# A fifth pair of seven half products in the front stage, and two gate tiles fewer in the paged steps

**Profile.** How to read it: one execution, slowest core, us unless ns; L and a number is a source line. 1 busy time by engine, 2 the same in 40 slices (tenths; PEclk the granted TensorE clock), 3 DMA queues, 4 the chain that set the end, 5 groups by cost and what they waited for, 6 DMA issues and landing times.

```text
span 852.9 us, 15840 instructions
## 1 busy us (share of the span) xinstructions
PE 844.0 (99%) x5453; PEld 768.0 (90%) x5453; DVE 657.0 (77%) x1044; ACT 499.0 (59%) x829; POOL 148.4 (17%) x213
## 2 busy tenths in 40 slices
PE   9999999999999999999999999999999999999996
PEld 9999999988998999999999999888887788888885
DVE  6998885788538769888888866967679889464777
ACT  7577443634433557776766755577787546363446
POOL 0000001463100122333333340000001012111123
PEclk9999999999999999999999999999999999999999
DMA  9526317544666487788888755424047685979586
GB/s 345 199 86 237 108 52 275 173 131 148 213 259 238 158 274 244 255 278 270 265 260 259 227 179 198 170 82 152 20 149 276 152 239 102 268 199 280 110 152 222
DMA packets 64879, 168.57 MB, mean 198 GB/s; under 512 B 9672, under 2 KB 27657, under 8 KB 62808
## 3 DMA queue, kind: packets, MB, share of 16 engines
q1 hardware_dynamic: 52672, 126.46, 43.0%
q0 software_dynamic: 10752, 33.56, 17.2%
q10 hardware_dynamic: 1376, 7.54, 2.5%
HBM read 156.14 MB, written 11.50 MB: 197 GB/s over the span
## 4 chain that ended last, share of the span: by engine, by line
PE 99%; ACT 0%; issue 0%; DVE 0%; POOL 0%; ACTq 0%; DVEq 0%; POOLq 0%
PE front_acc L94 9%; PE front_acc L96 9%; PE front_acc L95 9%; PE z L94 8%; PE z L96 7%; PE z L95 7%; PE pa_s L94 4%; PE pa_s L96 4%; PE pa_s L95 4%; PE pa_qk L96 3%; PE pa_qk L95 3%; PE pa_qk L94 3%; PE ps_o L1773 2%; PE ps_o L1774 2%; PE ps_s L1727 2%; PE pa_t L96 2%
## 5 line engine op out<-in xcount | busy, mean ns | idle before, releaser
L94 PE MATMUL z<-x_hi,w_hi 128*128 128x288 f32 x480 | 142.7, 297 | 0.0
L96 PE MATMUL z<-x_hi,w_lo 128*128 128x288 f32 x480 | 141.3, 294 | 0.0
L95 PE MATMUL z<-x_lo,w_hi 128*128 128x288 f32 x480 | 141.3, 294 | 0.0
L214 ACT ACTIVATE w_hi<-w_raw 128x1024 fp32r<-128x1024 f32 (+2 forms) x52 | 54.5, 1048 | 88.1 <-PE z L96 39.2
L1322 POOL DMA_DIRECT2D v_raw<-in_cache x128 | 69.0, 539 | 163.3 <-issue 161.7
L2352 ACT ACTIVATE o_hi<-o_raw 128x1024 fp32r<-128x1024 f32 x50 | 52.9, 1060 | 69.8 <-PE pa_s L3326 33.1
L94 PEld LDWEIGHTS z<-x_hi,w_hi 128*128 128x128 f32 x480 | 90.1, 188 | 2.7 <-issue 1.1
L221 DVE TENSOR_TENSOR w_lo<-w_raw,w_hi 128x1024 fp32r<-128x1024 f32 (+2 forms) x52 | 67.3, 1294 | 31.7 <-ACT w_hi L214 31.4
L95 PEld LDWEIGHTS z<-x_lo,w_hi 128*128 128x128 f32 x480 | 90.1, 188 | 1.7 <-issue 0.2
L96 PEld LDWEIGHTS z<-x_hi,w_lo 128*128 128x128 f32 x480 | 90.0, 188 | 0.0
L2606 DVE TENSOR_TENSOR o_lo<-o_raw,o_hi 128x1024 fp32r<-128x1024 f32 x50 | 60.9, 1221 | 33.9 <-ACT o_hi L2352 33.8
(11 more groups left out here) (628 smaller groups left out, 2530.5 us busy)
## 6 DMA issues: line engine op xcount, KB each, us to landing
k_raw<-in_cache SPq DMA_DIRECT2D x128, 192.0 KB, 3.4
w_raw<-in_w_feat SPq DMA_DIRECT2D x40, 512.0 KB, 4.7
v_raw<-in_cache POOLq DMA_DIRECT2D x128, 128.0 KB, 3.5
o_raw<-in_w_out POOLq DMA_DIRECT2D x30, 512.0 KB, 8.4
o_raw<-in_w_out SPq DMA_DIRECT2D x20, 512.0 KB, 8.7
w_raw<-in_w_mem_kv SPq DMA_DIRECT2D x16, 512.0 KB, 3.4
mix<-gate_spill SPq DMA_DIRECT2D x4, 1152.0 KB, 10.7
x_row<-in_x ACTq DMA_DIRECT2D x4, 1024.0 KB, 4.7
```

What stands on the lines that cost most here:

```text
L94: pe.matmul(out, a[0], b[0], start=start, stop=False, skip_group_check=onto)
L95: pe.matmul(out, a[0], b[1], start=False, stop=False, skip_group_check=onto)
L96: return pe.matmul(out, a[1], b[0], start=False, stop=stop, skip_group_check=onto)
L214: act.activation(hi_slot(s, u)[:, lo:w], s.wraw[:, raw_slot(u), lo:w], ACT.Copy).then_inc(s.w_hi, 1)
```

**Old kernel.**

- median of three runs: 854.45 us (854.42 to 854.62)
- profiled execution: 854.57 us, span 852.9 us
- PE busy: 844.0 us, 99%
- DVE busy: 657.0 us, 77%
- ACT busy: 499.0 us, 59%
- the chain that ended last: PE 99%
- DMA: 168.57 MB, mean 198 GB/s

**Computes.**

```python
def project(x, pos, attn_norm, w_in, q_a_norm, w_q_b, kv_a_norm, w_k_b):
    h = rms_norm(x, attn_norm)
    z = jnp.einsum('btd,de->bte', h, w_in)          # 576 tokens x 2048 -> Q_RANK.. | u | qm | gate
    q_a, ckv, krope, u, qm, gate = jnp.split(z, SPLIT_POINTS, axis=-1)
...
# sample group: 8 sequences, 16 pages of 128 cached tokens each
ck = jnp.concatenate([cache_ckv[layer, pages].reshape(-1, KV_RANK).astype(ck_new.dtype), ck_new], axis=0)
kr = jnp.concatenate([cache_krope[layer, pages].reshape(-1, QK_ROPE_DIM).astype(kr_new.dtype), kr_new], axis=0)
s = jnp.einsum('bthr,bsr->bhts', q_lat, ck) + jnp.einsum('bthe,bse->bhts', q_rope, kr)
p = softmax(where(mask, s, -inf));  o_lat = jnp.einsum('bhts,bsr->bthr', p, ck)
...
mix = jnp.concatenate([mla_out, pool_out, cross_out], axis=-1) * jax.nn.silu(gate)
x + jnp.einsum('bte,ed->btd', mix, w_out)
```

**Patch.** Two gate tiles leave the middle stage and are made in the front as a fifth pair. The middle then has 13 tiles, and `LONG`, the steps with a second part, shrinks from ten steps to two. The two tiles of gates stay in their own buffer until they are scaled, put through the sigmoid and stored. Loads that need the buffers of the pairs (pool weights, state, tables, memory tokens) come later by seven half products, and the last u tile gets a buffer of its own.

```diff
-PGATE, GATE, QM = range(0, 4), range(5, 17), (4, 17, 18, 19)
-FEATS, FRONT = 20, 5
+PGATE, GATE, QM = range(0, 4), range(5, 15), (4, 15, 16, 17)
+FEATS, FRONT = 18, 5
...
-RING_FREE = (23, 25, 27, 28)
+RING_FREE = (29, 32, 34, 35)
...
-PAIRS, TERMS = 4, 7
+PAIRS, TERMS = 5, 7
 PRODUCTS = PAIRS * TERMS
+OWN_READY = 4 * PAIRS
...
+PAIR_TILE = (0, 1)
+GATE_TILE = list(range(8, 12)) + list(range(2, 8)) + list(range(12, 16))
...
-            sp.wait_ge(s.st_used, 22)
+            load_units(sp, a, s, 8, 9)
+            sp.wait_ge(s.st_used, 30)
             sp.dma_start(wpr[:], a["w_pool_t"]).then_inc(wp_in, 16)
-            load_units(sp, a, s, 8, 9)
-            sp.wait_ge(s.st_used, 24)
+            sp.wait_ge(s.st_used, 31)
             mem_chunk(0)
...
-            load_units(sp, a, s, 10, 12)
+            sp.wait_ge(st_add, OWN_READY + 1)
+            load_units(sp, a, s, 11, 12)
+            sp.wait_ge(s.st_used, PRODUCTS)
             for dst, src in ((cos[:], a["cos_t"]), (sin[:], a["sin_t"]),
...
+                if u == 16:
+                    for i in range(2):
+                        sp.wait_ge(st_add, OWN_READY + 2 + i)
+                        sp.dma_start(s.spill[PAIR_TILE[i]], own_gates[:, i, :]).then_inc(out, 16)
...
+                if j in (5, 6):
+                    act.wait_ge(st_add, OWN_READY + j - 5)
+                    act.activation(bend(6 - j), own_gates[:, j - 5, :], ACT.Sigmoid).then_inc(st_cp, 1)
...
+                    if n_ == PAIRS - 1:
+                        dve.wait_ge(st_add, OWN_READY - 1)
+                        dve.tensor_tensor(own_gates[:, 0, :], s.wraw[:, RING_SLOT[3], 0:T], rbf, ALU.mult).then_inc(st_add, 1)
+                elif i == 6 and n_ == PAIRS - 1:
+                    dve.tensor_tensor(own_gates[:, 1, 0:TH], B, rbc[:, 0, :], ALU.mult)
+                    dve.tensor_tensor(own_gates[:, 1, TH:T], c22, rbc[:, 1, :], ALU.mult).then_inc(st_add, 1)
...
+                if j in (6, 7):
+                    dve.wait_ge(st_cp, 3 * PAIRS + j - 5)
+                    v = own_gates[:, j - 6, :]
+                    dve.tensor_tensor(v, v, bend(7 - j), ALU.mult).then_inc(st_add, 1)
...
-LONG = (*range(2, 29, 3), STEPS - 1)
+LONG = (14, STEPS - 1)
 assert QPARTS + STEPS + len(LONG) == PARTS
```

More of the change, by code:

```diff
@@ L60 @@
 RING_SLOT = (3, 0, 2, 1)
-RING_FREE = (23, 25, 27, 28)
+RING_FREE = (29, 32, 34, 35)
 TAKEN = KV_UNITS + AHEAD
-PAIRS, TERMS = 4, 7
+PAIRS, TERMS = 5, 7
 PRODUCTS = PAIRS * TERMS
+OWN_READY = 4 * PAIRS
 LOADS = "abcd"
 def roles():
-    at = [dict(zip("cdabXYZW", (4, 5, 7, 6, 0, 1, 2, 3)))]
+    at = [dict(zip("cdabXYZW", (6, 4, 5, 7, 0, 1, 2, 3)))]
     for _ in range(PAIRS - 1):
@@ L79 @@
 TERM_ROLE = "abYXcZd"
-GATE_TILE = list(range(8, 12)) + list(range(0, 8)) + list(range(12, 16))
+PAIR_TILE = (0, 1)
+GATE_TILE = list(range(8, 12)) + list(range(2, 8)) + list(range(12, 16))
 GT = 3
@@ L195, in hi_slot @@
     if u >= FIRST:
-        return high(s, u % SPL)
-    return high(s, u % HI if u < TAKEN else (u + 1) % HI)
+        return high(s, (u + 1) % SPL)
+    if u < TAKEN:
+        return high(s, u % HI)
+    return high(s, ((u if u < FIRST - 2 else 2 * FIRST - 3 - u) + 2) % HI)
 def hi_free(eng, s, u):
@@ L203, in hi_free @@
         return
-    before = u - (HI if u < FIRST + SPL else SPL)
+    before = u - {FIRST - 2: HI - 1, FIRST - 1: HI + 1}.get(u, HI if u < FIRST + SPL else SPL)
     if before >= 0:
@@ L289, in front_stage @@
         mhi = at("mem_hi", [P, KD, MT], F32R)
+        own_gates = at("gate_pair", [P, 2, T])
         at.at = th_at + 2 * 4 * 8 * TH
-        tails = place(nc, at.at, "tails", [P, 2, GR * P])
+        tails = place(nc, at.at + 4 * 2 * GR * P, "tails", [P, 2, GR * P])
         memkv, gt = at("memkv", [P, 2, 2 * MW]), at("gates_front", [P, GR - 1, T])
@@ L299, in front_stage @@
         s0, s1 = s.windows[:, 0, :], s.windows[:, 1, :]
+        u_late = s.u_late[:]
         x_row, x_diag = s.x_row, s.x_diag
@@ L378, in target @@
                 return s.zq[:, 2 * n + i, TH * half:TH * half + TH]
+            if n == PAIRS - 1:
+                at_ = TH * (2 * i + half - i)
+                return s.wraw[:, RING_SLOT[3], at_:at_ + TH]
+            if n == 3 and i == 1:
+                return u_late[:, TH * half:TH * half + TH]
             return U(2 * (n - 2) + i)[:, UPAD + TH * half:UPAD + TH * half + TH]
@@ L454, in _ @@
                 sp.dma_start(dst, src).then_inc(tab, 16)
-            load_units(sp, a, s, 9, 10)
+            load_units(sp, a, s, 9, 11)
             mem_chunk(2)
             mem_chunk(3)
-            load_units(sp, a, s, 10, 12)
+            sp.wait_ge(st_add, OWN_READY + 1)
+            load_units(sp, a, s, 11, 12)
+            sp.wait_ge(s.st_used, PRODUCTS)
             for dst, src in ((cos[:], a["cos_t"]), (sin[:], a["sin_t"]),
@@ L486, in _ @@
             sp.dma_start(a["o_mv"].rearrange("(i p) c -> p i c", p=P), memkv[:, :, MW:2 * MW]).then_inc(s.stored[0], 16)
-            sp.wait_ge(out, 16 * (6 + DB))
+            sp.wait_ge(out, 16 * (8 + DB))
             for i in range(GT):
@@ L506, in _ @@
             pool.wait_ge(st_in, 16)
-            pool.wait_ge(s.st_used, 26)
+            pool.wait_ge(s.st_used, 33)
             def close_gate(g):
@@ L524, in _ @@
                     pool.wait_ge(diff, g)
+                    pool.wait_ge(u_ready, 3 * GR)
                 cur, nxt, other = U(g), s0, s1
@@ L588, in ring_hi @@
                     if k == 0:
-                        act.wait_ge(s.st_used, 26)
+                        act.wait_ge(s.st_used, 33)
                         act.wait_ge(gx_in, 16)
@@ L663, in _ @@
                     act.activation(rx[:, 6, :], rx[:, 5, :], ACT.Sqrt).then_inc(root, 1)
-                if step == 26:
-                    act.wait_ge(s.st_used, 26)
+                if step == 33:
+                    act.wait_ge(s.st_used, 33)
                     load_row(TT)
             for j in range(AHEAD + HI, FIRST + 2 - KV_UNITS):
+                if j in (5, 6):
+                    act.wait_ge(st_add, OWN_READY + j - 5)
+                    act.activation(bend(6 - j), own_gates[:, j - 5, :], ACT.Sigmoid).then_inc(st_cp, 1)
                 if j == 5:
@@ L684, in _ @@
                     act.wait_ge(z_out, g + 1)
+                    if g < 2:
+                        act.wait_ge(st_add, OWN_READY + 3 - g)
                     if g >= 2:
@@ L690, in _ @@
                     act.wait_ge(m_chain, 6)
-                    act.wait_ge(out, 16 * (6 + DB))
+                    act.wait_ge(out, 16 * (8 + DB))
                     for i in range(2):
@@ L787, in finish_u @@
                 dve.wait_ge(st_add, 4 * (g // 2 + 3))
-                dve.tensor_tensor(us[:, g, :], v[:, UPAD + SEQ:UPAD + T], rbf[:, SEQ:T], ALU.mult).then_inc(u_ready, 1)
-                dve.tensor_tensor(v[:, UPAD:UPAD + SEQ], v[:, UPAD:UPAD + SEQ], rbf[:, 0:SEQ], ALU.mult).then_inc(u_ready, 1)
+                if g == GR - 1:
+                    dve.wait_ge(s.st_used, PRODUCTS)
+                made = u_late if g == GR - 1 else v[:, UPAD:UPAD + T]
+                dve.tensor_tensor(us[:, g, :], made[:, SEQ:T], rbf[:, SEQ:T], ALU.mult).then_inc(u_ready, 1)
+                dve.tensor_tensor(v[:, UPAD:UPAD + SEQ], made[:, 0:SEQ], rbf[:, 0:SEQ], ALU.mult).then_inc(u_ready, 1)
                 dve.wait_ge(u_ready, 3 * g + 1)
@@ L890, in _ @@
                     finish_u(1)
+                if step == 29:
+                    finish_u(2)
                 if step == 23:
@@ L893, in _ @@
                     rsqrt(dve, link, rx[:, 5, :], rx[:, 6, :], rx[:, 7, :], rx[:, 4, :])
-            finish_u(2)
             finish_u(3)
@@ L941, in _ @@
                     dve.wait_ge(s.w_used, FIRST - 2)
-                    dve.wait_ge(out, 16 * (6 + DB))
+                    dve.wait_ge(out, 16 * (8 + DB))
                     for i in range(2):
@@ L1010, in memory @@
                 if k == 0:
-                    pe.wait_ge(st_add, 4 * PAIRS)
+                    pe.wait_ge(st_add, OWN_READY + 1)
                 for i in range(2):
@@ L1186, in middle_stage @@
         kt_ps, kt_sb, vs_done = sem("q_ktp"), sem("q_kts"), sem("q_vs")
-        s.middle_sums = z[:, (2 * FEATS - 1) % 3, 0:TH]
+        s.middle_sums = z[:, 2 * FEATS % 3, 0:TH]
         half, z_out, bent, gated = sem("f_half"), sem("f_zout"), sem("f_bent"), sem("f_gated")
@@ L1487, in fill_sums @@
                             dve.wait_ge(half, p // 4 + 1)
-                        acc = z[:, (2 * j + hf) % 3, 0:TH]
+                        acc = z[:, (2 * j + hf + 1) % 3, 0:TH]
                         if j in GATE:
@@ L1660, in fill @@
                         k = kk + 8 * second
-                        last = product(pe, z[:, (2 * j + hf) % 3, 0:TH], [x[:, P * kk:P * kk + P] for x in w],
+                        last = product(pe, z[:, (2 * j + hf + 1) % 3, 0:TH], [x[:, P * kk:P * kk + P] for x in w],
```

(4 more changed lines are left out.)

**Effect.** Change in run time: +1.1%.

The changed kernel takes 864.26 us (863.66 to 864.67, four runs) against 854.54 us before: a ratio of 1.0113, 95% interval 1.0096 to 1.0131. It is slower by 9.7 us.

A forecast was written before the change was run, and what follows sets the result against it. The prediction took TensorE to bound the kernel everywhere. Its work falling by 3.2 us alone gave 851.3 us; about 5 us of TensorE idle time in the paged steps brought the forecast to 856.5 us, range 851 to 864.

The forecast's parts named there:

- TensorE's own work falls by 3.2 us: Whole kernel: eight half products leave the middle (25.3 us), seven enter the front (22.1 us); alone this gives 851.3 us.
- In a paged step TensorE would need 5.6 us and VectorE 5.5: Paged steps: with one part a step, TensorE needs 3.16 + 2.45 = 5.6 us; VectorE has 5.5 us of work left.
- TensorE idle for 0.16 us in each of 32 steps, 5 us in all: Paged steps: expected 5.75 to 5.8 us each because VectorE waits for ScalarE in a fixed order; idle time exceeds the saving.
- The page transfers would also be close to their limit, at 5.2 us of a step of 5.6: Paged steps: the DMA share of 0.82 over 6.67 us was to become about 5.2 us of 5.6.
- one weight load less in three steps: Paged steps: the reason given for the DMA share staying near 5.2 us, since only that load goes.
- The front has room for the two gates' scaling: Front: it was claimed to have room for the added scaling of the two gates; no time was added for it.
- The other side, VectorE packs to 98% and nothing stalls: Paged steps: VectorE lags by up to a step, its waits vanish; 851.3 us. Faster by over 0.2% had chance 0.34.

**Why the prediction was wrong in its size.**

The forecast was 856.5 us, slower by 2, with a range up to 864; the kernel took 864.26 us against 854.54. The direction was right, and so was the place, the paged steps. The term for TensorE's idle time in them was too small by more than half, and a small one for the front was missing.

- *TensorE's own work falls by 3.2 us.* Right. Seven half products of 24 matmuls at 0.132 us went into the front (22.1 us) and eight parts left the paged steps (25.3 us).
- *In a paged step TensorE would need 5.6 us and VectorE 5.5.* Right. In the changed kernel with the exponentials one step later and the low part of the values left out, TensorE doesn't wait in the late steps, and four of them take 22.56 us, 5.64 a step. In the changed kernel itself VectorE was busy for 44.6 of 50 us late in these steps, which is 5.5 us in a step of 6.2.
- *TensorE idle for 0.16 us in each of 32 steps, 5 us in all.* This is the step that failed. The 31 steps from the first page score to the last took 199.7 us before and 185.8 after, where TensorE needs 199.7 - 25.3 = 174.4. So 11.4 us were lost, 0.37 us a step and 0.57 in the late ones (24.83 against 22.56 us for four). The term had left VectorE 0.25 to 0.3 us a step for all of its waits; in the late steps it stood idle for 0.7 (6.2 less 5.5). Its waits did not shrink to that, because they stand in the same round as its work: VectorE adds scores and reduces maxima, ScalarE waits for them before the exponentials and makes the next high keys after them, VectorE waits for these, and TensorE for VectorE's low keys.
- *The page transfers would also be close to their limit, at 5.2 us of a step of 5.6.* They were not the limit. With VectorE relieved and the exponentials later, TensorE ran full for 70 us while 281 GB/s were moved, against 262 in the changed kernel. The share of the DMA engines was 0.87 there, 4.9 us of 5.64. The reason given, one weight load less in three steps, was wrong by a factor of two: two parts use one load, so eight parts fewer are four loads.
- *The front has room for the two gates' scaling.* Nearly: the front grew by 23.0 us instead of 22.1. TensorE waited 0.5 us there for a low weight part; for the other 0.4 us no cause was looked for.
- *The other side, VectorE packs to 98% and nothing stalls.* That did not happen. VectorE was 88% busy in these steps (164 of 186 us), and its waits for ScalarE's high rope keys did not vanish: 7.4 us, against 6.2 before the change.

The main cause of the measured outcome: in the paged steps TensorE was made the lighter engine, and the round between VectorE and ScalarE that delivers the low part of the keys took over as the pace. It cost 11.4 us where only 3.2 us of matmuls were saved; with 0.9 us in the front the sum is 11.4 + 0.9 - 3.2 = 9.1 us, the difference of the spans. Three runs show it. With the exponentials taken one step later and the work unchanged, the kernel took 859.9 us. With 1.0 us a step taken from VectorE instead (the low part of the values left out), it took 856.2 us. With both it took 854.7 us, and TensorE's waits for the low keys fell from 8.0 to 0.3 us; the 31 steps then took 176.9 us, 2.5 more than TensorE needs. That the front is not to blame is shown twice: these three kernels had it unchanged, and in the kernel before, with 22.1 us of matmuls left out of the paged steps and nothing else touched, the time fell by 15.1 us only.

ScalarE is a link of the round too. With 19.5 us less of its work in these steps (the high part of the values renewed in 64 of 1024 columns only) the kernel took 860.6 us, 3.7 less; 25.0 us less of VectorE's work gave 8.1.

What stays open is how the loss divides between VectorE's amount of work and its place in the order. Less work alone gives 8.1 us back, the order alone 4.3, and both together 9.5, so they cover in part the same loss. The kernel before with its matmuls left out lost only 6.8 us although VectorE had 6 us more to do in the paged steps than in the changed kernel (170 against 164 us); its parts and weight splits fall on other steps, and that was not tried by itself.

The Trainium skill, in Perfetto Trace Analysis, Optimizing Scalar/DVE Operations, says that these engines can cause bubbles on others without being saturated. This case's trace agrees: VectorE was 88% and ScalarE 73% busy (164 and 136 of 186 us) while TensorE lost 11.4 us. The Trainium skill, in the same page, Identifying the Most-Contended Engine, looks for the engine with the highest occupancy, and for TensorE goes by its weight loads and not by its matmuls' busy time. In the paged steps of the changed kernel that still names TensorE (weight loads 168 of 186 us, 90%), closely before VectorE's 88%, while each wait of its matmuls there ended on VectorE.

**What to carry to other kernels.**

Where one engine is full and a second is at 88%, ask what the second would wait for if the first got faster. Its waits for a third engine can stay when it becomes the pace, as they did here, and a load that fits on paper (5.5 us of work in a step of 5.6) should be priced with them. Filler work for the matmul engine is cheap inside steps whose length the other engines would set without it: moving eight parts out of such steps gave back 13.9 us and cost 23.0 in the front. To find which wait matters, don't go by the longest in the list: look for the instruction that is ready only just in time in step after step (here the low keys, 0.26 us ahead of the scores), and follow it back.

**What the runs showed that I had not expected.**

- ScalarE's long wait in front of the weight slots was harmless. With the exponentials one step later it was 29.1 us in the paged steps; moving the weight splits too cut it to 15.5 us and left the time at 860.2 us, against 859.9 without that move.
- A stall of TensorE costs more than the wait that is listed. Its idle time in the paged steps was 8.0 us in 12 waits, and they took 11.4 us longer than its matmuls need. One of the stalls, from the trace of the changed kernel (start, us, what):

```profile
443.72 0.28 PE L1810 MATMUL ps_o<-v_hi,probs_t 128*128 128x256 f32 x1
443.84 0.28 PE L1811 MATMUL ps_o<-v_lo,probs_t 128*128 128x256 f32 x1
444.90 0.47 PE L1764 MATMUL ps_s<-kt_hi,q_lat 128*128 128x512 f32 x1 [0.78 <-DVE k_lo L1551]
445.21 0.40 PE L1765 MATMUL ps_s<-k_lo,q_lat 128*128 128x512 f32 x1
```

From start to start it is 1.06 us where the matmuls just before come every 0.12, so 0.94 us are lost for 0.78 listed: a listed wait begins where the last matmul is shown to end, which is later than the next could have started. The second score matmul then comes 0.31 us behind the first, against 0.23 in most steps without a wait. Added up over the 32 steps, the first score matmuls came 13.9 us behind their predecessors (3.5 before the change) and the second ones 8.9 us behind the first (7.9 before): 10.4 + 1.0 us, the whole 11.4. The longer display of a first score matmul (0.47 us, not 0.40) is no sure sign of a stall: it is there in 19 of 32 steps after, and in 5 of 32 before, where nothing waited.
- VectorE reached 92% in the kernel before with matmuls left out (170 of 184 us) and 88% in the changed one (164 of 186 us). Its parts and weight splits fall on other steps there; whether that is the reason was not tried.
